# The samples' old states in a state-space scan: 64-column products with scaled C, or 128-column products with plain C and a later scaling

## The chip, the cores and the metric

The kernel runs on one core of a Trainium2 chip. The metric is the device time of one execution in microseconds (us), as the median of three runs. A core has a matrix engine (PE, whose weight loads the profile lists by themselves as PEld), a vector engine (DVE), a scalar engine (ACT), GpSimd (POOL) and a queue engine for transfers (SP). They run side by side and wait for each other at semaphores.

## The reference, cut to what matters

The reference is one step of a two-layer decoder, for a prompt of 256 tokens and for 8 samples of 8 tokens each. The change lies in the first layer, in the Mamba-2 scan (SSD). Its 32 heads of 64 channels stand in 4 groups of 8 heads; the heads of a group share the vectors B and C (128 states). For the samples, one chunk of 8 tokens, it computes:

```
a_cs   = cumsum(dt * a_head)                            # per head, over the tokens
y_diag = einsum(C, B, exp(segsum(a)), x*dt)             # within the chunk
y_off  = einsum('bclgn,bcgepn,bcgel->bclgep', C, states_in, exp(a_cs))
y      = y_diag + y_off + d_skip * x
```

`y_off` is what the old states, `state_ssm` (8 samples, 32 heads, 64 x 128), give to the output. The factor `exp(a_cs)` depends on token and head, not on the state index n over which C and the state are contracted. So it can be put on C before the product or on the result after it.

## The kernel before, in words

Activations lie with channels on the 128 partitions and 320 tokens (256 of the prompt, 64 of the samples) along the free axis. The kernel is a long row of projection tiles: for each, 1 MB of weights is loaded by SP, ACT copies it to a rounded high part (`high`, line 123), DVE makes the low part (`low`, line 128), and PE makes 48 products of 128x128 by 320 columns (`Proj.parts`, lines 167 and 172). Tiles alternate between PSUM banks 0 and 1; DVE empties them (`ShortConv.vector`, lines 754 to 788, in the stage of the change).

The scan is laid between these tiles. `Scan.steps(j)` says which of its steps run before tile j of the short convolution's projection (64 tiles). A group takes 15 tiles, starting at tile 2 + 15 g:
- A and B (at offsets 0 to 6): the units u = 0, 1 (two prompt chunks of 128 tokens) and u = 2 (all samples, n = 64 tokens). A turns x and B to token rows, spreads the cumulated decays over partitions (line 1031), and makes the masked weights `mx` and, for u = 1 and 2, `ce` = exp(a_cs) times C (ACT line 1124, DVE line 1183). `ce` is [128 states, 8 heads, n tokens]. B multiplies `xr` with `mx` into bank YO (2); for u = 1 it adds the state's part.
- P (offset 6): the prompt's final state is turned in bank ST (3) and copied out by ACT (line 1130).
- T (offsets 6 to 13): the old state of a sample is turned on PE (line 1070) and copied by ACT to `s0t` (line 1136): [128 states, 8 heads x 64 channels].
- N (offsets 7 to 14): PE makes the sample's new state part (line 1082) and then its old-state part of y (line 1090), added into bank YO. DVE updates the state (line 1205), POOL stores it and loads the next.
- J (offset 15, together with step A of the next group): DVE joins y of the samples: x times d_skip plus bank YO (`join`, line 1147). Its count `joined` releases PE's step B of the next group.

An output for head hh stands at partitions 64 * (hh % 2) and column block hh // 2. The line of the diff that the old-state part is about:

```
m = mm(e.bank[self.YO][p0:p0 + 64, c0:c0 + TS], self.s0t[q % 2][:, HD * hh:HD * hh + HD],
       self.ce[:, hh, TS * a:TS * a + TS], start=False, stop=True, skip_group_check=True)
```

The second operand is stationary (its columns become the output's partitions), the third is moving.

Of the kernel before, what the change touches and what calls it, by code (L numbers as in the profile page):

```python
# [10 lines left out]
ALU = mybir.AluOpType  # L11
# [5 lines left out]
TP = 256  # L17
NB, TS = 8, 8
TSA = NB * TS
# [776 lines left out]
class Scan:  # L796
# [205 lines left out]
    def tensor(self, pe, kind, g, a):  # L1002
        e, s, nc, mm = self.e, self.s, self.e.nc, self.e.nc.tensor.matmul
        if kind == "A":
            u, k = a, 3 * g + a
            n, tri, _, tok = self.unit(u)
            if k == 0:
                pe.wait_ge(self.conv.s["silu_done"], CCH)
                pe.wait_ge(s["ready_v"], 1)
                pe.wait_ge(s["ready_s"], 1)  # L1010
                pe.wait_ge(s["sel_r"], 1)
            elif u == 0:
                pe.wait_ge(s["s0t"], NB * g)
            else:
                pe.wait_ge(s["xr"], k)
                pe.wait_ge(s["cbm"], k)
            for i in range(4):
                m = nc.tensor.transpose(e.bank[self.XT][0:n, 128 * i:128 * i + 128], e.xbc(4 * g + i)[:, tok], e.ident)
            m.then_inc(s["xt"], 1)
            nc.tensor.transpose(e.bank[self.BC][0:n, 0:128], e.xbc(16 + g)[:, tok], e.ident)  # L1020
            mm(e.bank[self.BC][0:n, 128:128 + n], e.xbc(16 + g)[:, tok], e.xbc(20 + g)[:, tok], start=True, stop=True).then_inc(s["bc"], 1)
            if u == 0 and g:
                pe.wait_ge(s["new_out"], NB * g)
            elif u:
                pe.wait_ge(s["exped"], 2 * k)
                if u == 2:
                    pe.wait_ge(s["es"], 4 * g + 2)
            for q in range(2):
                for hh in range(4):
                    h = 8 * g + 4 * q + hh  # L1030
                    m = mm(e.bank[self.SP + q][:, hh * n:hh * n + n], self.selr[:, h:h + 1].to_broadcast([96, 128]), self.sp3[:, tok],
                           start=True, stop=True)
                m.then_inc(s["spread"], 1)
        if kind == "B":
            u, k = a, 3 * g + a
            n = self.unit(u)[0]
            pe.wait_ge(s["xr"], k + 1)
            pe.wait_ge(s["weights"], 2 * k + 2)
            pe.wait_ge(s["joined"], k)
            if u == 1:  # L1040
                pe.wait_ge(s["ce"], 4 * g + 2)
                pe.wait_ge(s["st_out"], 2 * g + 1)
            for hh in range(8):
                p0, t = 64 * (hh % 2), hh // 2
                out = e.bank[self.YO][p0:p0 + 64, t * n:t * n + n]
                m = mm(out, self.xr[0:n, HD * hh:HD * hh + HD], self.mx[0:n, hh, 0:n], start=u < 2 or hh < 2, stop=u == 0, skip_group_check=True)
                if u == 1:
                    m = mm(out, self.st[:, HD * hh:HD * hh + HD], self.ce[:, hh, 0:n], start=False, stop=True, skip_group_check=True)
            m.then_inc(s["within"], 1)
            if u < 2:  # L1050
                pe.wait_ge(s["btok"], k + 1)
                if u == 0 and g:
                    pe.wait_ge(s["pst_out"], g)
                mm(e.bank[self.ST][:, 0:512], self.btok[0:n, :], self.xd[0:n, :], start=True, stop=True).then_inc(s["state"], 1)
        if kind == "P":
            pe.wait_ge(s["st_out"], 2 * g + 2)
            for i in range(4):
                m = nc.tensor.transpose(e.bank[self.ST][:, 128 * i:128 * i + 128], self.st[:, 128 * i:128 * i + 128], e.ident)
            m.then_inc(s["pst_turned"], 1)
        if kind == "T":  # L1060
            q = NB * g + a
            if a == 0:
                pe.wait_ge(s["xr"], 3 * g + 3)
            elif a == 1:
                pe.wait_ge(s["cbm"], 3 * g + 3)
            else:
                pe.wait_ge(s["s0t"], q - 1)
            pe.wait_ge(self.s0_in[q % 4], 16 * (q // 4 + 1))
            for i in range(4):
                m = nc.tensor.transpose(e.bank[self.XT + a % 2][:, 128 * i:128 * i + 128], self.s0[q % 4][:, i, :], e.ident)  # L1070
            m.then_inc(s["s0_turned"], 1)
        if kind == "N":
            q = NB * g + a
            if a == 0:
                pe.wait_ge(s["bmk"], g + 1)
            if a < 2:
                pe.wait_ge(s["exped"], 6 * g + 6)
                pe.wait_ge(s["es"], 4 * g + 4)
            else:
                pe.wait_ge(s["new_out"], q - 1)  # L1080
            for i in range(4):
                m = mm(e.bank[self.SP + a % 2][:, 128 * i:128 * i + 128], self.xd[0:TSA, 128 * i:128 * i + 128], self.bmk[:, a, :], start=True, stop=True)
            m.then_inc(s["new"], 1)
            pe.wait_ge(s["s0t"], q + 1)
            if a == 0:
                pe.wait_ge(s["ce"], 4 * g + 4)
            for hh in range(8):
                p0, t = 64 * (hh % 2), hh // 2
                c0 = t * TSA + TS * a
                m = mm(e.bank[self.YO][p0:p0 + 64, c0:c0 + TS], self.s0t[q % 2][:, HD * hh:HD * hh + HD],  # L1090
                       self.ce[:, hh, TS * a:TS * a + TS], start=False, stop=True, skip_group_check=True)
            m.then_inc(s["incoming"], 1)

    def scalar(self, act, kind, g, a):
        e, s, f = self.e, self.s, self.e.nc.scalar.activation
        if kind == "A":
            u, k = a, 3 * g + a
            n = self.unit(u)[0]
            act.wait_ge(s["bc"], k + 1)
            if u:  # L1100
                act.wait_ge(s["state"], 2 * g + u)
            elif g:
                act.wait_ge(s["bmk"], g)
            f(self.btok[0:n, :], e.bank[self.BC][0:n, 0:128], ACT.Copy).then_inc(s["btok"], 1)
            if k == 0:
                act.wait_ge(self.o.s["spilled"], 16)
            else:
                act.wait_ge(s["within"], k)
            for q in range(2):
                act.wait_ge(s["spread"], 2 * k + q + 1)  # L1110
                for hh in range(4):
                    h = 8 * g + 4 * q + hh
                    m = f(self.mx[0:n, 4 * q + hh, 0:n], e.bank[self.SP + q][0:n, hh * n:hh * n + n], ACT.Relu,
                          scale=-1.0, bias=self.acs[0:n, u, h:h + 1])
                m.then_inc(s["below"], 1)
            for q in range(2):
                act.wait_ge(s["below"], 2 * k + q + 1)
                m = self.mx[0:n, 4 * q:4 * q + 4, 0:n]
                f(m, m, ACT.Exp, scale=-1.0).then_inc(s["exped"], 1)
            if u:  # L1120
                if u == 1 and g:
                    act.wait_ge(s["incoming"], NB * g)
                for q in range(2):
                    f(self.ce[:, 4 * q:4 * q + 4, 0:n], e.bank[self.SP + q][:, 0:4 * n].rearrange("p (a l) -> p a l", a=4),
                      ACT.Exp).then_inc(s["es"], 1)
# [12 lines left out]
    def join(self, dve, g, u):  # L1138

        e, s, k = self.e, self.s, 3 * g + u  # L1140
        n, _, _, tok = self.unit(u)
        dve.wait_ge(s["within"], k + 1)
        if u == 2:
            dve.wait_ge(s["incoming"], NB * g + NB)
        for i in range(4):
            x = e.xbc(4 * g + i)[:, tok]
            m = e.nc.vector.scalar_tensor_tensor(x, x, self.dhp[:, 4 * g + i:4 * g + i + 1], e.bank[self.YO][:, i * n:i * n + n], ALU.mult, ALU.add)
        m.then_inc(s["joined"], 1)

    def vector(self, dve, kind, g, a):  # L1150
        e, s, v, h = self.e, self.s, self.e.nc.vector, self.chain
        if kind == "A":
# [22 lines left out]
            for q in range(2):  # L1175
                dve.wait_ge(s["exped"], 2 * k + q + 1)
                m = self.mx[0:n, 4 * q:4 * q + 4, 0:n]
                v.tensor_tensor(m, m, self.cbm[0:n, 0:n].unsqueeze(1).to_broadcast([n, 4, n]), ALU.mult).then_inc(s["weights"], 1)
            if u:
                for q in range(2):  # L1180
                    dve.wait_ge(s["es"], 2 * (2 * g + u - 1) + q + 1)
                    m = self.ce[:, 4 * q:4 * q + 4, 0:n]
                    v.tensor_tensor(m, m, e.xbc(20 + g)[:, tok].unsqueeze(1).to_broadcast([128, 4, n]), ALU.mult).then_inc(s["ce"], 1)
        if kind == "B" and a < 2:
# [1642 lines left out]
def build(nc, d):  # L2827
    e = Trunk(nc, d)
    with ExitStack() as ctx:
# [11 lines left out]
        e.a_split = [e.at("x_hi", 84, [128, KC, T], F32R), e.at("x_lo", 104, [128, KC, T], F32R)]  # L2841
        e.a_rhs = lambda k: (e.a_split[0][:, k, :], e.a_split[1][:, k, :])
        xs, bc = e.at("ssd_x", 124, [128, KC, T]), e.at("ssd_bc", 144, [128, CCH - KC, T])
        e.xbc = lambda c: xs[:, c, :] if c < KC else bc[:, c - KC, :]
        e.ysc = e.at("ysc", 154, [128, KC, T])
        e.tail, e.sctail = e.at("conv_tail", 204, [128, CCH, 27]), e.at("sc_tail", 206.53125, [128, KC, 18])
# [53 lines left out]
```

## Time and profile before

| | |
|---|---|
| median of 3 runs | 2090.99 us (2089.61 to 2091.37) |
| profiled execution, in all | 2088.11 us |
| its span, first to last instruction | 2086.5 us |
| granted clock of TensorE, mean | 0.993 |
| PE, PEld, DVE, ACT, POOL busy | 97%, 93%, 55%, 45%, 10% |

The rows come from one profiled execution. Times in a timeline count from the start of the span. In a timeline, instructions of one form that follow each other are merged to one row: start, time from the first's start to the last's end, and their number (x8). A form as 128*64 is the stationary block: rows (contracted) by columns. PE and PEld overlap, so their rows do too.

### The profile page before, as it was taken

To read this page: it belongs to the slowest core of one execution; us is meant where nothing else is said; L and a number is where in the kernel's file an instruction comes from. 1 tells how busy PE (TensorE), PEld (TensorE's weight loads), DVE (VectorE), ACT (ScalarE), POOL (GpSimd) and SP (SyncE) were. 2 spreads that over 40 slices of the span, in tenths; PEclk is the share of its full clock that TensorE was granted. 3 is DMA by queue.
4 is the path that set the end of the run, shared out by engine and by line. 5 is a ranking of instruction groups with operands and counts; after the bars stand their busy time and mean duration, and the time that the engine had idled before them with its cause. 6 is when DMAs were issued, how large, how long until landed. Compare 5 with 4: busy or idle time off the path is not lost. (4 is left out here: it accounts for less than half of the span.)

```text
span 2086.5 us, 40155 instructions
## 1 busy us (share of the span) xinstructions
PE 2031.1 (97%) x15826; PEld 1932.7 (93%) x15826; DVE 1153.6 (55%) x1832; ACT 936.9 (45%) x1533; POOL 209.1 (10%) x362
## 2 busy tenths in 40 slices
PE   6999999999999999999999999999999999999996
PEld 5899999999999999999999999899888888999996
DVE  5647766546455464556545544654554565565446
ACT  7535455325334253245533335533555555444443
POOL 1001000010110101000010000020134333200000
PEclk9999999999999999999999999999999999999998
DMA  9487555564664655565555557386789888765842
GB/s 246 120 244 181 143 142 134 135 177 127 162 164 119 176 140 150 161 189 142 145 148 156 148 173 231 122 250 196 214 254 271 263 255 257 216 192 149 248 151 69
DMA packets 539533, 373.29 MB, mean 179 GB/s; under 512 B 14907, under 2 KB 509688, under 8 KB 538474
## 3 DMA queue, kind: packets, MB, share of 16 engines
q1 hardware_dynamic: 519666, 306.53, 53.1%
q0 software_dynamic: 19680, 64.20, 9.7%
q8 instruction: 126, 2.06, 0.4%
q14 instruction: 61, 0.50, 0.1%
HBM read 349.48 MB, written 21.19 MB: 178 GB/s over the span
## 5 line engine op out<-in xcount | busy, mean ns | idle before, releaser
L123 ACT ACTIVATE w_high<-w_raw 128x2048 fp32r<-128x2048 f32 x232 | 443.5, 1912 | 652.4 <-PE bank L172 592.4
L128 DVE TENSOR_TENSOR w_low<-w_raw,w_high 128x2048 fp32r<-128x2048 f32 x232 | 530.7, 2289 | 219.5 <-ACT w_high L123 219.3
L167 PE MATMUL bank<-x_hi,w_high 128*128 128x320 f32 x1664 | 495.1, 312 | 0.0
L167 PE MATMUL bank<-x_lo,w_high 128*128 128x320 f32 x1664 | 489.5, 309 | 0.0
L167 PEld LDWEIGHTS bank<-x_hi,w_high 128*128 128x128 f32 x1664 | 312.3, 188 | 1.1
L167 PEld LDWEIGHTS bank<-x_lo,w_high 128*128 128x128 f32 x1664 | 312.5, 188 | 0.2
L172 PE MATMUL bank<-x_hi,w_low 128*128 128x320 f32 x1664 | 260.9, 309 | 0.0
L172 PEld LDWEIGHTS bank<-x_hi,w_low 128*128 128x128 f32 x1664 | 248.3, 188 | 0.0
L167 PE MATMUL bank<-xo_x_hi,w_high 128*128 128x320 f32 x640 | 198.0, 323 | 1.9 <-issue 1.6
L167 PE MATMUL bank<-xo_x_lo,w_high 128*128 128x320 f32 x640 | 189.0, 309 | 0.0
L2211 POOL DMA_DIRECT2D value_pages<-in_cache_v x232 | 124.9, 538 | 213.0 <-issue 134.6
L167 PEld LDWEIGHTS bank<-xo_x_hi,w_high 128*128 128x128 f32 x640 | 120.2, 188 | 12.3 <-issue 10.4
L167 PEld LDWEIGHTS bank<-xo_x_lo,w_high 128*128 128x128 f32 x640 | 120.5, 188 | 0.5
L172 PE MATMUL bank<-xo_x_hi,w_low 128*128 128x320 f32 x640 | 106.5, 312 | 0.0
L172 PEld LDWEIGHTS bank<-xo_x_hi,w_low 128*128 128x128 f32 x640 | 95.6, 188 | 1.7 <-issue 1.7
L2401 ACT ACTIVATE past_keys<-bank 128x512 f32<-128x512 f32 x128 | 65.6, 597 | 62.7 <-PE bank L2294 62.7
L1392 DVE TENSOR_TENSOR xt<-xt,bank 128x320 f32<-128x320 f32 x80 | 38.5, 485 | 95.5 <-PE bank L172 94.7
L167 PE MATMUL bank<-ysc_hi,w_high 128*128 128x320 f32 x256 | 76.3, 313 | 0.0
L167 PE MATMUL bank<-y_hi,w_high 128*128 128x320 f32 x256 | 75.3, 309 | 0.0
L167 PE MATMUL bank<-y_lo,w_high 128*128 128x320 f32 x256 | 75.3, 309 | 0.0
L167 PE MATMUL bank<-ysc_lo,w_high 128*128 128x320 f32 x256 | 75.3, 309 | 0.0
L2584 DVE TENSOR_REDUCE ms_gate<-bank 128x2 f32<-128x512 f32 x32 | 22.1, 690 | 94.1 <-PE bank L2313 94.1
(452 smaller groups left out, 3487.4 us busy)
## 6 DMA issues: line engine op xcount, KB each, us to landing
w_raw<-in_ev_w_in SPq DMA_DIRECT2D x104, 1024.0 KB, 5.8
w_raw<-in_od_w_in SPq DMA_DIRECT2D x40, 1024.0 KB, 6.5
w_raw<-in_ev_w_out SPq DMA_DIRECT2D x32, 1024.0 KB, 6.0
key_pages<-in_cache_k SPq DMA_DIRECT2D x256, 128.0 KB, 3.0
value_pages<-in_cache_v POOLq DMA_DIRECT2D x232, 128.0 KB, 3.5
w_raw<-in_ca_w_kv SPq DMA_DIRECT2D x16, 1024.0 KB, 6.9
w_raw<-in_ca_w_q SPq DMA_DIRECT2D x16, 1024.0 KB, 5.8
w_raw<-in_od_w_out SPq DMA_DIRECT2D x16, 1024.0 KB, 5.9
```

Source lines behind the costliest of these rows:

```text
L123: self.nc.scalar.activation(self.w_high[n % HI][:], self.w_raw[n % RAW][:], ACT.Copy).then_inc(self.w_hi, 1)
L128: self.nc.vector.tensor_tensor(self.w_low[n % RAW][:], self.w_raw[n % RAW][:], self.w_high[n % HI][:].bitcast(F32), ALU.subtract).then_inc ...
L167: e.nc.tensor.matmul(out, hi[:, k, cols], rhs(k)[part], start=(k == 0 and part == 0), stop=False)
L172: m = e.nc.tensor.matmul(out, lo[:, k, cols], rhs(k)[0], start=False, stop=k == self.kch - 1)
L1392: e.nc.vector.tensor_tensor(e.xt[:, t, :], e.xt[:, t, :], p.bank(t)[:, 0:T], ALU.add).then_inc(e.bank_free, 1)
L2211: eng.dma_start(dst[c % 4][:, g:g + 1, :], src[ds(page, 1), :, 256 * hp:256 * hp + 256].rearrange("n t c -> t n c")).then_inc(sem, 16)
L2401: f(self.kt_past[:, 2 * bi + hi, :], b[:], ACT.Copy).then_inc(s["turn_out"], 1)
L2584: h.put(v.tensor_reduce(self.gate[:, 2 * a:2 * a + 2], b2(bank[:]), AX.X, ALU.add))
```

## The change

For the samples (u = 2) `ce` is no longer multiplied by C: it stays exp(a_cs). Step N multiplies the old states with C itself, which is the same for all heads of the group, so one product takes 128 channels (two heads) as its stationary block: 4 products in place of 8. They write bank ST, at its own columns, instead of adding into bank YO. In `join` DVE multiplies bank ST by `ce` for each half of the partitions, and adds the result after the d_skip step. PE's first N step of a group waits for ACT's copy of the prompt state out of bank ST instead of for `ce`; ACT's `ce` for u = 1 of the next group waits for `joined` instead of `incoming`.

```diff
@@ tensor, kind "B"
-                pe.wait_ge(s["ce"], 4 * g + 2)
+                pe.wait_ge(s["ce"], 2 * g + 2)
-                m = mm(out, self.xr[0:n, HD * hh:HD * hh + HD], self.mx[0:n, hh, 0:n], start=u < 2 or hh < 2, stop=u == 0, skip_group_check=True)
+                m = mm(out, self.xr[0:n, HD * hh:HD * hh + HD], self.mx[0:n, hh, 0:n], start=True, stop=u != 1, skip_group_check=True)
@@ tensor, kind "N"
             pe.wait_ge(s["s0t"], q + 1)
             if a == 0:
-                pe.wait_ge(s["ce"], 4 * g + 4)
-            for hh in range(8):
-                p0, t = 64 * (hh % 2), hh // 2
-                c0 = t * TSA + TS * a
-                m = mm(e.bank[self.YO][p0:p0 + 64, c0:c0 + TS], self.s0t[q % 2][:, HD * hh:HD * hh + HD],
-                       self.ce[:, hh, TS * a:TS * a + TS], start=False, stop=True, skip_group_check=True)
+                pe.wait_ge(s["pst_out"], g + 1)
+            for i in range(4):
+                m = mm(e.bank[self.ST][:, i * TSA + TS * a:i * TSA + TS * a + TS], self.s0t[q % 2][:, 128 * i:128 * i + 128],
+                       e.xbc(20 + g)[:, TP + TS * a:TP + TS * a + TS], start=True, stop=True)
             m.then_inc(s["incoming"], 1)
@@ scalar, kind "A"
-                    act.wait_ge(s["incoming"], NB * g)
+                    act.wait_ge(s["joined"], 3 * g)
@@ join
         if u == 2:
             dve.wait_ge(s["incoming"], NB * g + NB)
+            dve.wait_ge(s["es"], 4 * g + 4)
+            for p in range(2):
+                rows = slice(64 * p, 64 * p + 64)
+                scale = self.ce[rows, p:8:2, 0:n]
+                h.put(v.tensor_tensor(scale, scale, e.bank[self.ST][rows, 0:4 * n].rearrange("p (i l) -> p i l", i=4), ALU.mult))
         for i in range(4):
             x = e.xbc(4 * g + i)[:, tok]
-            m = e.nc.vector.scalar_tensor_tensor(x, x, self.dhp[:, 4 * g + i:4 * g + i + 1], e.bank[self.YO][:, i * n:i * n + n], ALU.mult, ALU.add)
+            m = v.scalar_tensor_tensor(x, x, self.dhp[:, 4 * g + i:4 * g + i + 1], e.bank[self.YO][:, i * n:i * n + n], ALU.mult, ALU.add)
+        if u == 2:
+            h.put(m)
+            h.hold(dve)
+            for p in range(2):
+                rows = slice(64 * p, 64 * p + 64)
+                x = e.xs[rows, 4 * g:4 * g + 4, tok]
+                m = v.tensor_tensor(x, x, self.ce[rows, p:8:2, 0:n], ALU.add)
         m.then_inc(s["joined"], 1)
@@ vector, kind "A"
-            if u:
+            if u == 1:
                 for q in range(2):
-                    dve.wait_ge(s["es"], 2 * (2 * g + u - 1) + q + 1)
+                    dve.wait_ge(s["es"], 4 * g + q + 1)
```

`h.put` counts an instruction and `h.hold` waits until all counted ones are done. `e.xs` is a new name for the x part of `e.xbc`.

## Rows read from the trace of the kernel before

**Rows 1.** The page's first part: busy time of each engine.
```profile
PE 2031.1 (97%) x15826; PEld 1932.7 (93%) x15826; DVE 1153.6 (55%) x1832; ACT 936.9 (45%) x1533; POOL 209.1 (10%) x362
```

**Rows 2.** Windows: the stage of the scan, busy us, granted clock, DMA share, GB/s.
```profile
core 0: us, PE busy (x) PEld busy (x) DVE busy (x) ACT busy (x) POOL busy (x), PEclk, DMA share, GB/s
330.00:890.00 560.00, 560.00 (x4373) 540.43 (x4372) 307.22 (x504) 215.40 (x325) 48.66 (x65) 1.00 0.58 152
```

**Rows 3.** Waits from 330 to 890 us: us in total, times, longest.
```profile
ACT w_high L123 <- PE bank L172: 328.4, 63, 7.0
...
PEld bank L1082 <- issue: 5.5, 32, 0.2
```

**Rows 4.** Weight loads by form: number, busy us, mean ns of one, idle before.
```profile
L1082 PEld LDWEIGHTS bank<-b_masked,scan_xd 64*128 64x128 f32 x256 | 30.8, 187 | 5.5 <-issue 5.5
...
L1090 PEld LDWEIGHTS bank<-scan_ce,s0t 128*64 128x64 f32 x512 | 17.5, 137 | 3.9
...
L911 PEld LDWEIGHTS bank<-batch_totals,const 32*64 32x64 f32 x64 | 1.9, 132 | 0.2 <-issue 0.2
...
L1021 PEld LDWEIGHTS bank<-ssd_bc 128*64 128x64 f32 x8 | 0.8, 134 | 0.8 <-issue 0.8
```

**Rows 5.** Timeline of the weight loads, the scan's step before one tile.
```profile
406.10 0.96 PEld L1082 LDWEIGHTS bank<-b_masked,scan_xd 64*128 64x128 f32 x8 [0.17 <-issue]
407.18 0.55 PEld L1090 LDWEIGHTS bank<-scan_ce,s0t 128*64 128x64 f32 x16
407.75 0.19 PEld L167 LDWEIGHTS bank<-x_hi,w_high 128*128 128x128 f32 x1
```

**Rows 6.** Timeline of the weight loads of other small products.
```profile
335.69 0.97 PEld L1031 LDWEIGHTS bank<-scan_sums,sel_r 96*128 96x128 f32 x8
336.59 0.19 PEld L167 LDWEIGHTS bank<-x_hi,w_high 128*128 128x128 f32 x1
...
372.25 0.19 PEld L1021 LDWEIGHTS bank<-ssd_bc 128*64 128x64 f32 x2 [0.20 <-issue]
372.51 0.97 PEld L1031 LDWEIGHTS bank<-scan_sums,sel_r 96*128 96x128 f32 x8
...
232.72 0.30 PEld L902 LDWEIGHTS bank<-scan_a,const 128*128 128x128 f32 x2 [0.20 <-issue]
232.94 0.30 PEld L903 LDWEIGHTS bank<-scan_a,const 128*128 128x128 f32 x2
...
262.57 1.94 PEld L911 LDWEIGHTS bank<-batch_totals,const 32*64 32x64 f32 x64 [0.19 <-issue]
```

**Rows 7.** Timeline of the weight loads of row transposes in the opening.
```profile
54.50 0.14 PEld L270 LDWEIGHTS bank<-const,x_rows 64*128 64x128 f32 x1 [0.17 <-issue]
54.70 0.20 PEld L270 LDWEIGHTS bank<-const,kv_turned 128*128 128x128 f32 x2
```

**Rows 8.** Timeline of ACT, PEld, DVE and PE around the new waits.
```profile
391.45 0.58 ACT L1130 ACTIVATE state_rows<-bank 128x512 f32<-128x512 f32 x1
...
397.86 0.55 PEld L1090 LDWEIGHTS bank<-scan_ce,s0t 128*64 128x64 f32 x16
...
478.03 0.85 DVE L1147 SCALAR_TENSOR_TENSOR ssd_x<-ssd_x,scan_dhp,bank 128x64 f32<-128x64 f32 x4
479.27 0.42 DVE L761 TENSOR_TENSOR sc_pad<-bank,sc_c 128x256 f32<-128x256 f32 x1 [0.39 <-PE bank L172]
...
481.44 2.28 DVE L128 TENSOR_TENSOR w_low<-w_raw,w_high 128x2048 fp32r<-128x2048 f32 x1
...
486.21 1.09 PE L1046 MATMUL bank<-scan_mx,scan_xr 128*64 128x128 f32 x16
...
492.67 1.13 ACT L1124 ACTIVATE scan_ce<-bank 128x512 f32<-128x512 f32 x2
```

**Rows 9.** DVE by form: number, busy us, mean ns of one, idle before.
```profile
L781 DVE TENSOR_TENSOR sc_u<-bank,sc_y 128x256 f32<-128x256 f32 x16 | 6.8, 424 | 46.1 <-PE bank L172 46.1
...
L1183 DVE TENSOR_TENSOR scan_ce<-scan_ce,ssd_bc 128x256 f32<-128x256 f32 x8 | 3.0, 410 | 0.0
```

More of the change, by code:

```diff
@@ L1141, in join @@
         n, _, _, tok = self.unit(u)
+        v, h = e.nc.vector, self.chain
         dve.wait_ge(s["within"], k + 1)
@@ L2843, in build @@
         xs, bc = e.at("ssd_x", 124, [128, KC, T]), e.at("ssd_bc", 144, [128, CCH - KC, T])
+        e.xs = xs
         e.xbc = lambda c: xs[:, c, :] if c < KC else bc[:, c - KC, :]
```

## The prediction

> **What bounds the kernel now.** I read the page's table of busy time first [rows 1]: the matrix engine (PE) is busy for 97% of the span, VectorE (DVE) for 55%, ScalarE (ACT) for 45%. A share over the whole span does not tell what the scan's stage is limited by, so the stretch from 330 to 890 us, in which every touched instruction lies, is read by itself in the windows view: PE is busy for all 560 of 560 us at a granted clock of 1.00 (its upper level, 2.4 GHz), DVE for 307, ACT for 215 [rows 2]. The list of waits of the same stretch says the same in another way: PE is in no row as one that waits for another engine. Its weight loads (PEld) show only "issue" gaps of 0.2 us, and ACT and DVE wait for PE's projection tiles, 328 us in ACT's largest row alone [rows 3]. So in this stage one us more or less of PE work is one us of the kernel, and work of DVE and ACT costs nothing as long as it stays inside those waits.
>
> A projection product with 320 moving columns takes 0.147 us, start to start. The scan's own products have few columns, and for them the view of the weight loads by form is the one to read: it has their number and their stationary shape [rows 4]. Their pace is not in that view, since records of neighbours overlap. It has to be taken from the timeline: the merged row of n loads, less one load's duration, divided by n - 1.
>
> **The products of the old states.** Before, one sample takes 8 products (a head each) of a 128x64 stationary block with 8 moving columns. The view counts 512 loads for 256 products [rows 4], so an f32 product is two load-and-multiply pairs. In the timeline the 16 pairs of a sample stand from 407.18 us, and the next projection tile begins at 407.75: 0.57 us [rows 5]. The pace of the loads is (0.55 - 0.137) / 15 = 27.5 ns.
>
> After, it is 4 products, so 8 pairs, of a full 128x128 stationary block with the same 8 columns. What is the pace of such a pair? The kernel has no f32 pair of exactly this form, but four neighbours bound it:
> - the new-state products of the same step (64x128 stationary, 128 moving): 8 loads in 0.96 us, (0.96 - 0.188) / 7 = 0.110 us [rows 5];
> - the spread products (96x128 stationary), once with 128 and once with 64 moving columns: 0.97 us for 8 loads both times, 0.111 us [rows 6]. Halving the moving columns changed nothing, so the 0.11 us belongs to the load and not to the stream;
> - the running sums (128x128 stationary, 32 moving): 232.72 to 232.94 for two loads, 0.11 us [rows 6];
> - C times B with 64 stationary columns, both passes into the same half of the array: 0.19 - 0.134 = 0.056 us [rows 4, 6], about half of 0.11.
>
> So the price goes by stationary columns: 0.11 us for 128, 0.056 for 64. The 27.5 ns of the old form are half of 0.056 again, and there the heads alternate between output partitions 0 to 63 and 64 to 127. I read that as two halves of the array that load side by side. The early totals, 64 loads of 64 columns that alternate in the same way with 8 moving columns, keep the same pace: (1.94 - 0.132) / 63 = 28.7 ns [rows 4, 6]. "Two heads in one product" thus halves the instructions, but every one of them costs four times as much: 8 x 0.110 = 0.88 us from the first load to the next tile's first load, against 0.57. With the 0.1125 us that the spread products and the tile behind them show (335.69 to 336.59 for 8) it would be 0.90 [rows 6]. I take 0.90: +0.33 us a sample.
>
> **The edges of the block.** Wherever the stationary shape changes between 64 and 128 columns or rows, the timeline has a longer step. From the last new-state load (406.10 + 7 x 0.110 = 406.87) to the first old-state load are 0.31 us instead of 0.11, and from the last of those (407.18 + 15 x 0.0275 = 407.59) to the tile 0.16 [rows 5]. Between shapes with 128 columns and 96 or more rows it is 0.12 (spread products to tile) [rows 6]. After the change the edge to the tile has no change of shape; that is why I count 0.90 and not more. Were it drained like the others, the block would last 7 x 0.110 + 0.188 + 0.02 = 0.98 us (last load complete), or 1.08 as the new-state block does: +0.41 or +0.51. The first edge (64 rows to 128) still changes shape. A row transpose of 64 rows followed by one of 128 shows 0.20 us there, against 0.06 between two of 128 [rows 7], so I leave it as it is. If it is no change of mode, the 0.20 us come back: +0.13 a sample.
> The Trainium skill (TensorEngine Tiling (Array Packing), section Key Properties) says that a change of tiling mode, not of tile, drains TensorE. The traced edges agree with it; by that rule a sample would have one drain fewer, which gives +0.33, and without it the sum would be that of the drained edge, +0.41.
>
> Sum for PE: 4 groups x 8 samples x 0.33 = +10.6 us. Bounds: 32 x 0.13 = +4 and 32 x 0.51 = +16. The bound below zero is the first rival.
>
> **The other parts.** The flags start and stop of the within-chunk products move no instruction. PE's wait for the scaled C falls and one for the copied prompt state comes: that copy ends at 391.45 + 0.58 = 392.03, and the first product that would wait runs at about 397.9 [rows 8]; nothing is paid. Had it been late, all of PE's queue would stand behind it.
>
> DVE loses two products of 128x256 in each group, 0.41 each, and its join of the samples gains two of 64x256 that read the bank (nearest row 128x256 from a bank, 0.42), two adds of 64x256 (0.41) [rows 9], with a hold between them for which I allow 0.1 us. The join grows from 0.85 to about 2.6 us and ends near 480.7 instead of 478.9 [rows 8]. Three things queue behind it: the evacuation of the tile at 479.27 (1.4 us late, its bank wanted by PE at about 486.2 when the tile now running is done), the low part of the weights at 481.44 (wanted after 490), and the "joined" count, for which PE's next group waits at 486.21 [rows 8]. The shortest cover is 5 us, so I take 0. With the cover gone it would be 4 x 1.8 = 7 us. The same join is now what frees the samples' bank for the next group's state product, behind the same wait, 486.21 or later. ACT's changed wait (joined instead of incoming) guards an exponential at 492.67, 12 us after the join [rows 8]; 0. It would hold ACT's queue, the weights' high part first. No DMA is moved. The state loads of POOL hang on the updates of the old states, which only shift with PE.
>
> The profiled execution took 2088.1 us in all, for a span of 2086.5; the sum makes it 2098.7. The median of the runs shown is 2091.0, 2.9 above it, and the same 10.6 us on the median give 2101.6, with 2100 to 2105 as this case's own range (+9 to +14, the edge being the difference).
>
> **Rivals.**
> 1. *Faster: a price per pair.* If a pair with 8 moving columns costs the same whatever its stationary block, 8 pairs take 8 x 27.5 ns = 0.22 us instead of 0.57: 32 x -0.35 = -11 us, 2080. For it speaks that the pace of 27.5 ns was seen with 8 columns only. Against it stand the running sums, whose 32 columns still took 0.11 us a load, and the spread products with 64 [rows 6]. It decides if a 128-column load costs under 0.57 / 8 = 0.071 us. Chance 0.08.
> The Trainium skill (TensorE: Matmul & The Clock Gate, section "Wait — 56ns, not 53.3ns?") has a floor of about 25 ns from start to start for small matmuls. By that floor alone the block would shrink to 0.2 us, close to this rival's 2080; the running sums' row speaks for another limit above the floor.
> 2. *No drain at the first edge*: +0.13 a sample, 2095.3, on the border of what is no change. Chance 0.08.
> 3. *The extra is absorbed*, since PE somewhere would have waited anyway: the waits show no such place [rows 3]. 2091. Chance 0.04.
> 4. *Loads that do not overlap*: with a moving part so short, each load may wait for the pair before it, 0.188 us a pair: 8 x 0.188 = 1.50, +0.93 a sample, 2121. The 0.11 us of the running sums speaks against it. Chance 0.03.
> 5. *The join is late after all*: the sum plus up to 7 us, 2109. Chance 0.03.
>
> **How the numbers follow.** The forecast gets 0.74: 2102. A time within 0.2% (2087 to 2095) cannot be told from no change here. The 80% range runs from 2095 (rival 2) to 2108 (the 1.08 us block). Slower: 0.74 + 0.03 + 0.03 and half of rival 2, 0.84; same: the other half and rival 3, 0.08; faster 0.08.
>
> **What would show it.** In the profile after: 256 loads of form 128x128 on the new line; 8 loads of a sample in about 0.96 us; the next tile 0.88 to 0.90 us behind their start; PE still without a wait in this stage, and the stage from 330 to 890 longer by some 10 us; the join near 2.6 us long with DVE's next evacuation behind it and no PE gap. I am wrong if the loads follow at under 0.07 us, if the edge between new and old states shrinks from 0.31 to 0.11 us, or if PE shows waits at the join.

## The result, and the profile after

The changed kernel takes 2100.58 us (median of 5 runs, 2099.43 to 2102.18) against 2090.99 us: the medians differ by 9.6 us. The ratio taken over all runs is 1.0049, which stands for 10.2 us, with a 95% interval of 1.0038 to 1.0061. The forecast was 2102 from 2095 to 2108.

First the step of one sample in the timeline of the weight loads of the changed kernel (start, time to the end of the last load, form, number). It answers to [rows 5]:

```profile
410.29 0.50 PEld L1070 LDWEIGHTS bank<-const,s 128*128 128x128 f32 x4
410.96 0.96 PEld L1082 LDWEIGHTS bank<-b_masked,scan_xd 64*128 64x128 f32 x8 [0.17 <-issue]
412.04 0.97 PEld L1088 LDWEIGHTS bank<-ssd_bc,s0t 128*128 128x128 f32 x8
...
873.11 0.96 PEld L1082 LDWEIGHTS bank<-b_masked,scan_xd 64*128 64x128 f32 x8 [0.17 <-issue]
874.20 0.97 PEld L1088 LDWEIGHTS bank<-ssd_bc,s0t 128*128 128x128 f32 x8
875.09 0.19 PEld L167 LDWEIGHTS bank<-x_hi,w_high 128*128 128x128 f32 x1
```

Half as many loads take longer: 8 in 0.97 us, (0.97 - 0.192) / 7 = 0.111 us each, where 16 took 0.55. From the first of them to the next tile it is 875.09 - 874.20 = 0.89 us against 0.57, with the step in front unchanged (0.67 us from the transposes to the new-state products, 1.08 from those to the old-state ones).

The same, summed over the stage, is in two rows of each trace. First the changed kernel, then the kernel before; each gives the start of the first and of the last block of old-state loads (the two windows of the changed kernel end inside a block, so they count fewer loads than 8):

```profile
402.39 0.19 PEld L1088 LDWEIGHTS bank<-ssd_bc,s0t 128*128 128x128 f32 x1
...
883.41 0.74 PEld L1088 LDWEIGHTS bank<-ssd_bc,s0t 128*128 128x128 f32 x6
```

```profile
868.66 0.55 PEld L1090 LDWEIGHTS bank<-scan_ce,s0t 128*64 128x64 f32 x16
```

Before, the first stands at 397.86 [rows 8] and the last at 868.66: 470.80 us. After, it is 402.39 to 883.41: 481.02 us. That is 10.22 us for 31 samples, 0.330 each, and 10.6 for 32. The forecast had 0.33. Taken whole, from the load of the scan's first transposes (334.89 before, 339.43 after) to the first load of the tile behind the last sample (869.23 and 884.30), the stage lasts 534.3 us before and 544.9 after: +10.5 us.

The profiled spans differ by more, 2100.5 against 2086.5. Some 4.5 us of that lie ahead of the change: the scan's first transposes start at 334.9 before and at 339.4 after. In that part the changed kernel's execution had a granted clock of 0.94 and 0.96 in two windows where the other had 1.00 (columns as in [rows 2]; first the changed kernel, then the kernel before):

```profile
30.00:60.00 30.00, 26.73 (x198) 24.70 (x198) 20.27 (x22) 23.30 (x28) 0.00 (x0) 0.94 0.68 174
...
260.00:300.00 40.00, 40.00 (x314) 39.79 (x313) 26.20 (x41) 22.19 (x41) 0.00 (x0) 0.96 0.52 138
```

```profile
30.00:60.00 30.00, 28.33 (x224) 26.29 (x223) 22.56 (x24) 24.04 (x29) 0.00 (x0) 1.00 0.69 180
...
260.00:300.00 40.00, 40.00 (x325) 39.79 (x324) 25.87 (x39) 20.99 (x39) 0.00 (x0) 1.00 0.51 136
```

No line of the diff touches that part, and the medians of five runs each are only 9.6 us apart. A difference of two profiled spans is here not the effect of the change; the stage's own is.

The join of the samples, on DVE and then on PE, in the changed kernel:

```profile
485.21 0.86 DVE L1148 TENSOR_TENSOR scan_ce<-scan_ce,bank 64x256 f32<-64x256 f32 x2
486.10 0.86 DVE L1151 SCALAR_TENSOR_TENSOR ssd_x<-ssd_x,scan_dhp,bank 128x64 f32<-128x64 f32 x4
486.99 0.85 DVE L1158 TENSOR_TENSOR ssd_x<-ssd_x,scan_ce 64x256 f32<-64x256 f32 x2
487.88 0.42 DVE L761 TENSOR_TENSOR sc_pad<-bank,sc_c 128x256 f32<-128x256 f32 x1
```

```profile
490.94 2.51 PE L172 MATMUL bank<-x_hi,w_low 128*128 128x320 f32 x16
493.38 1.09 PE L1046 MATMUL bank<-scan_mx,scan_xr 128*64 128x128 f32 x16
```

It takes 487.84 - 485.21 = 2.6 us. The evacuation behind it has no idle time in front of it any more (0.39 us before, [rows 8]), but PE goes from the tile to the next group's products without a gap, 5.5 us after the join's end. In the waits PE is again in no row that names another engine, and the rows of its weight loads repeat those of before to the digit. The rows here are for 330 to 905 us, since the stage ends later; ACT's row is therefore not to be set beside the 328.4 of [rows 3]:

```profile
ACT w_high L123 <- PE bank L172: 337.7, 63, 7.3
...
PEld bank L1082 <- issue: 5.5, 32, 0.2
```

### The profile page after: what moved, and what is told of

It is laid out like the page before. It is cut to its first block and busy times, and to the rows that moved or that the text cites. A ratio compares the mean times of both kernels' runs of the same rounds, so it can differ in the third digit from the quotient of the medians.

```text
span 2100.5 us, 39651 instructions
## 1 busy us (share of the span) xinstructions
PE 2044.3 (97%) x15570; PEld 1946.5 (93%) x15570; DVE 1157.8 (55%) x1840; ACT 937.4 (45%) x1533; POOL 209.6 (10%) x362
```

## The experiments

The column theory: a load of weights costs by its stationary columns, loads into different halves or quarters of the output partitions run side by side, and a change of the stationary block's shape costs about 0.2 us more. Its rivals are named at each run. All kernels were timed beside the kernel before, whose median was 2089.28 us in the first four experiments and 2089.93 in the last three.

**e1: heads one by one, everything else as changed.**

```diff
-            for i in range(4):
-                m = mm(e.bank[self.ST][:, i * TSA + TS * a:i * TSA + TS * a + TS], self.s0t[q % 2][:, 128 * i:128 * i + 128],
+            for hh in range(8):
+                p0, i = 64 * (hh % 2), hh // 2
+                m = mm(e.bank[self.ST][p0:p0 + 64, i * TSA + TS * a:i * TSA + TS * a + TS], self.s0t[q % 2][:, HD * hh:HD * hh + HD],
```

> Only the merging of two heads is undone: again 8 products with 64 stationary columns, alternating between the halves of the output partitions, but with plain C, into the bank of their own and with the later scaling by VectorE as in the changed kernel. Column theory (a load costs by its stationary columns, halves load side by side, a change of stationary shape costs an extra 0.1 to 0.2 us): the block of a sample goes back from 0.89 to about 0.57 us, the time to 2091 (2089 to 2093), the same as before. Join theory (the loss is the longer join, the changed waits or the separate bank): stays at 2100 or above.

Measured: 2090.31 us, ratio 1.0005 (0.9996 to 1.0014).

```profile
401.33 0.55 PEld L1089 LDWEIGHTS bank<-ssd_bc,s0t 128*64 128x64 f32 x16
401.90 0.19 PEld L167 LDWEIGHTS bank<-x_hi,w_high 128*128 128x128 f32 x1
```

The block is back at 0.57 us and the time at that of before. So the whole loss is the merging of two heads in one product. The plain C, the bank of its own, the changed waits and the longer join together are within 3 us (0.14%) of nothing. The trace is sharper: from the first transposes to the tile behind the last sample it is 534.3 us, as before.

**e2: the kernel before, neighbours in the same half.**

```diff
-            for hh in range(8):
+            for hh in (0, 2, 4, 6, 1, 3, 5, 7):
```

> The kernel before, with the 8 heads of a sample in the order 0 2 4 6 1 3 5 7, so that neighbours write the same half of the output partitions; number, shape and data of the products unchanged. Column theory with halves side by side: the loads of a half follow each other at 0.056 us, 16 of them in about 0.9 us less what overlaps at the one change of half, block 0.90 to 0.95 us instead of 0.57, +11 to +12 us, about 2102. Rival (the pace of 27.5 ns is a price per pair of small shape, whichever half it goes to): no change, 2091.

Measured: 2098.93 us, ratio 1.0044 (1.0030 to 1.0058).

```profile
402.17 0.80 PEld L1090 LDWEIGHTS bank<-scan_ce,s0t 128*64 128x64 f32 x16
402.99 0.19 PEld L167 LDWEIGHTS bank<-x_hi,w_high 128*128 128x128 f32 x1
```

Only the order of the same 8 products changed, and nearly all of the loss of the changed kernel is there: the block lasts 0.82 us, 32 x 0.25 = +8.0 us. The price per pair is refuted. The size was off: 0.82 us, where 0.90 to 0.95 were expected. The mean of (0.80 - 0.137) / 15 = 44 ns a load is not the pace of a half. The starts of the single loads in the traces show why (ns from the first load of a block; the 32 blocks of a trace agree within 1 ns):

| kernel | starts of the loads |
|---|---|
| before | 0 6 55 61 110 117 169 175 227 234 285 292 344 350 402 409 |
| e2 | 0 55 111 169 228 **260** 286 **315** 344 **371** 403 **429** **488** **546** **604** **663** |

In e2 they form two rows with the same steps of 55 to 59 ns; the second is in bold. The records do not name the half, but the first two loads of each row last 132 to 136 ns and all others 138, so a row can be told by its beginning. Inside one half a load follows the other after 58 ns, close to the 56 of the single product with 64 moving columns. The second half's row begins at 260 ns, while three loads of the first half have still to start. In its turn it would have begun at 403 + 58 = 461. These 0.20 us of overlap are what the expectation had too small. Before, the two rows run side by side from the start, 6 or 7 ns apart.

**e3: quarters.** On the changed kernel:

```diff
-            for i in range(4):
-                m = mm(e.bank[self.ST][:, i * TSA + TS * a:i * TSA + TS * a + TS], self.s0t[q % 2][:, 128 * i:128 * i + 128],
+            for k in range(16):
+                p0, i = 32 * (k % 4), k // 4
+                m = mm(e.bank[self.ST][p0:p0 + 32, i * TSA + TS * a:i * TSA + TS * a + TS], self.s0t[q % 2][:, 32 * k:32 * k + 32],
```

> The changed kernel with 16 products of 32 stationary columns for a sample, which go round the four quarters of the output partitions (32 load-and-multiply pairs). Column theory without a floor: four quarters side by side, 32 x 8 ns = 0.26 us plus the edge, block about 0.35 us, -7 us against before, 2084. With a floor per pair at the 27 ns seen so far: 32 x 0.027 = 0.88, block about 0.98 us, +13 us against before, 2104. The pace tells whether 27.5 ns in the kernel before was the load of 64 columns in two halves or a price per pair.

Measured: 2083.47 us, ratio 0.9972 (0.9962 to 0.9983).

```profile
402.01 0.35 PEld L1089 LDWEIGHTS bank<-ssd_bc,s0t 128*32 128x32 f32 x32
402.38 0.19 PEld L167 LDWEIGHTS bank<-x_hi,w_high 128*128 128x128 f32 x1
```

Four times the instructions of the changed kernel, in 0.37 us instead of 0.89: (0.35 - 0.112) / 31 = 7.7 ns a load. A floor per pair near 27 ns does not hold for such loads. The 27.5 ns of the kernel before were the load of 64 columns in two halves. The single loads start at 0, 7, 13, 20, then 28, 35, 42, 48, then 57, 63, 70, 77 ns: four rows side by side, with a load every 28 to 32 ns in each. So 32 columns are not cheap by themselves: one place takes about 31 ns for 32 columns, 58 for 64 and 111 for 128, and the rest of the gain is that four places load at once. No run keeps 32-column loads in one quarter.

**e4: the kernel before, new-state products over 128 rows.** The 64 additional rows of the masked B are zeros, so the sums stay the same:

```diff
-        self.bmk = e.at("b_masked", 188.5, [TSA, NB, 128])
+        self.bmk = e.at("b_masked", 188.5, [128, NB, 128])
...
-                m = mm(e.bank[self.SP + a % 2][:, 128 * i:128 * i + 128], self.xd[0:TSA, 128 * i:128 * i + 128], self.bmk[:, a, :], start=True, stop=True)
+                m = mm(e.bank[self.SP + a % 2][:, 128 * i:128 * i + 128], self.xd[:, 128 * i:128 * i + 128], self.bmk[:, a, :], start=True, stop=True)
...
+                else:
+                    v.memset(self.bmk[TSA:128, :, :], 0.0)
```

> The kernel before, with the new-state products of the samples contracted over 128 rows instead of 64 (the masked B gets 64 more rows of zeros, written once), so that the stationary shape is 128x128 like that of the transposes before them. Drain theory (every change of stationary shape costs about 0.2 us): the step from the transposes to these products falls from 0.31 to 0.11 us, the one from them to the old-state products stays at 0.31, 32 x 0.2 = -6.4 us, 2084.5. Rival (the 0.31 us are the semaphore waits that stand at these places): no change, 2091.

Measured: 2082.47 us, ratio 0.9968 (0.9956 to 0.9980).

```profile
399.03 0.50 PEld L1070 LDWEIGHTS bank<-const,s 128*128 128x128 f32 x4
399.50 0.97 PEld L1082 LDWEIGHTS bank<-b_masked,scan_xd 128*128 128x128 f32 x8
400.60 0.55 PEld L1090 LDWEIGHTS bank<-scan_ce,s0t 128*64 128x64 f32 x16
401.16 0.19 PEld L167 LDWEIGHTS bank<-x_hi,w_high 128*128 128x128 f32 x1
```

From the transposes to the new-state products it is 0.47 us instead of 0.67, and the "issue" gap of 0.17 us in front of them is gone, with the same semaphore waits in the same places. A sample's step falls from 2.32 us to 2.13. The gap was the change of shape from 128 to 64 rows, not the waits.

**e5: the same edit on the changed kernel.**

> The changed kernel with the new-state products contracted over 128 rows (64 of zeros), so that transposes, new-state products, old-state products and projection tile all have a 128x128 stationary block. Drain theory: two steps of 0.31 us fall to 0.11 each, block of old states still 0.89 us; 32 x 0.4 = -12.8 us against the changed kernel's +10, so -2.6 against before, about 2086.5. Rival (only the change of rows is dear, or the waits at the edges are): -6 against the changed kernel or none, 2094 or 2100.

Measured: 2087.74 us, ratio 0.9988 (0.9979 to 0.9997).

```profile
399.42 0.50 PEld L1070 LDWEIGHTS bank<-const,s 128*128 128x128 f32 x4
399.89 0.97 PEld L1082 LDWEIGHTS bank<-b_masked,scan_xd 128*128 128x128 f32 x8
400.78 0.97 PEld L1088 LDWEIGHTS bank<-ssd_bc,s0t 128*128 128x128 f32 x8
401.68 0.19 PEld L167 LDWEIGHTS bank<-x_hi,w_high 128*128 128x128 f32 x1
```

Now every load of a step, whatever it belongs to, begins 0.11 us after the one before it. 0.89 us from the new-state products to the old-state ones, where it was 1.08: so the edge from 64 to 128 rows did cost 0.2 us in the changed kernel, as the prediction assumed when it left it standing. In the kernel before, rows and columns change at this edge together (1.08), and in e4 only the columns do (1.10): one change or both, the price is the same.

**e7 and e8: both gains together**, once on the changed kernel (e3 with e4's edit) and once on the kernel before, where C stays scaled and the products go into bank YO:

```diff
-            for hh in range(8):
-                p0, t = 64 * (hh % 2), hh // 2
-                c0 = t * TSA + TS * a
-                m = mm(e.bank[self.YO][p0:p0 + 64, c0:c0 + TS], self.s0t[q % 2][:, HD * hh:HD * hh + HD],
+            for k in range(16):
+                p0, c0, hh = 32 * (k % 4), k // 4 * TSA + TS * a, k // 2
+                m = mm(e.bank[self.YO][p0:p0 + 32, c0:c0 + TS], self.s0t[q % 2][:, 32 * k:32 * k + 32],
                        self.ce[:, hh, TS * a:TS * a + TS], start=False, stop=True, skip_group_check=True)
```

> The changed kernel with 32-column products in quarters for the old states and 128-row new-state products, both edits that gave time by themselves. If they add: 2089.3 - 5.8 - 6.8 = 2076.7. If the drain between a 128x128 and a 128x32 shape costs more than between 64x128 and 128x32: less of the second, up to 2080.

> The kernel before (scaled C, accumulated in the bank of the within-chunk products, no later scaling) with 32-column products in quarters and 128-row new-state products. Column theory: plain or scaled C and the bank are nothing to TensorE, so the same time as the same two edits on the changed kernel, about 2076.7. Rival (the samples' own bank or the plain C gives a part of the gain, or the longer join costs a part): differs from it by over 2 us.

Measured: e7 2076.45 us, ratio 0.9937 (0.9924 to 0.9951); e8 2076.35 us, ratio 0.9938 (0.9925 to 0.9952). Of e8:

```profile
398.46 0.50 PEld L1070 LDWEIGHTS bank<-const,s 128*128 128x128 f32 x4
398.93 0.97 PEld L1082 LDWEIGHTS bank<-b_masked,scan_xd 128*128 128x128 f32 x8
400.02 0.35 PEld L1089 LDWEIGHTS bank<-scan_ce,s0t 128*32 128x32 f32 x32
400.39 0.19 PEld L167 LDWEIGHTS bank<-x_hi,w_high 128*128 128x128 f32 x1
```

The gains add, and both kernels are the fastest measured here, 13 us under the kernel before. That they agree, to 0.01 us in the length of the traced stage (521.90 and 521.91), says once more that plain or scaled C and the choice of the bank are worth nothing in time.

The table sets the step of one sample (from the transposes' first load to the tile's first load) against the times. The fourth column is the difference in the length of the traced stage, from the first transposes to the tile behind the last sample; it leaves out the scatter of the parts around the stage. The last is the ratio less one, times the kernel before's median in the same experiments.

| kernel | step, us | 32 x difference | traced stage | measured difference |
|---|---|---|---|---|
| before | 0.67 + 1.08 + 0.57 = 2.32 | | 534.3 us | |
| changed | 0.67 + 1.08 + 0.89 = 2.64 | +10.2 | +10.5 | +10.2 |
| e1, heads one by one | 0.67 + 1.09 + 0.57 = 2.33 | +0.3 | 0.0 | +1.0 |
| e2, same half | 0.66 + 1.09 + 0.82 = 2.57 | +8.0 | +8.1 | +9.2 |
| e3, quarters | 0.67 + 1.08 + 0.37 = 2.12 | -6.4 | -6.3 | -5.9 |
| e4, 128 rows | 0.47 + 1.10 + 0.56 = 2.13 | -6.1 | -6.0 | -6.7 |
| e5, changed and 128 rows | 0.47 + 0.89 + 0.90 = 2.26 | -1.9 | -1.9 | -2.5 |
| e7 and e8, quarters and 128 rows | 0.47 + 1.09 + 0.37 = 1.93 | -12.5 | -12.4, -12.4 | -13.2, -13.0 |

The steps agree with the traced stage within 0.3 us and with the measured differences within 1.2 us, so nothing but the loads on PE is needed to explain them.

## Why the prediction was right

- *The bound.* PE was the bound of the stage, and every us of PE work was one of the kernel: the table shows it up and down.
- *The pace of the new pairs.* Taken as 0.110 to 0.1125 us from other products with 128 stationary columns, one of them with 32 moving columns; measured 0.111 with 8. The block came out at 0.89 us against 0.90, 0.33 us a sample over the stage as forecast.
- *Halves side by side.* Shown by e2, with the order of the heads alone, and by e3, with quarters. The supporting figure held too: 58 ns from load to load inside a half, where 56 were taken, and two such rows side by side in the kernel before. This term was in no sum.
- *The edges.* That the edge to the tile no longer drains, while the one from 64 to 128 rows still does, was the choice between +0.33 and +0.41 or +0.13 a sample. The changed kernel's trace shows the first (0.89 to the tile), e5 the second. What the prediction calls a longer step at the tile was small already: before, the tile's first load starts 0.16 us after the last old-state load, 0.02 after that one is done, against 0.11 without a change.
- *The join.* Priced at 2.6 us, measured 2.6; its cover of 5 us held, and e1 bounds all parts of the change beside the merging to 3 us.
- *The rivals.* The price per pair is refuted by e2 and e3. Loads that do not overlap would have shown 0.188 us a pair; they show 0.111. The extra was not absorbed and the join was not late. Two sums are rounded loosely (rival 2 comes to 2095.2, the range's upper end to 2107.3); nothing hangs on it.

## What to carry to other kernels

Before small products are merged, count stationary columns and output partitions, not instructions: with few moving columns an f32 product costs its weight load, and narrow blocks that go round halves or quarters of the output partitions load side by side (8 columns by 512 channels: 0.89 us in 128-column blocks, 0.57 in 64, 0.37 in 32). Order neighbours so that they alternate. Keep the rows and columns of the stationary blocks the same from one group of small products to the next, if need be with rows of zeros: in front of the new-state and of the old-state products a change cost about 0.2 us, as much as two 128-column loads. The change back to the tile's shape cost 0.05 us at most (0.16 from load to load in the kernel before, 0.13 in e3, against 0.11).

## What the runs showed of the hardware

- Loads of 32 columns that go round four quarters follow each other every 7.7 ns, far under the 27.5 ns that had looked like a floor in the kernel before.
- Contracting over 128 rows instead of 64 costs nothing by itself (8 loads in 0.97 us against 0.96) and saves the edge.
- Two halves give the full factor of two: inside a half a 64-column load follows the other after 58 ns, whether the other half is busy (before) or not (the first five loads of e2), and the halves run 6 or 7 ns apart.
- A load for the other half can start ahead of loads that stand before it in the program: in e2 the second half begins while three loads of the first have not started.
- A change of rows (e5 against the changed kernel), of columns (e4) or of both (the kernel before) in front of the old-state products costs the same 0.2 us.
